# Products into unused banks on TensorE, between the last output projection and the first expert product, in a one-core transformer step

## The chip, the cores and the metric

The kernel is one program on one core of one Trainium2 chip. The metric is the device time of one execution in microseconds (us), as the median over the runs of a kernel. TensorE (PE in the profile) multiplies, VectorE (DVE) and ScalarE (ACT) work elementwise, GpSimd (POOL) does some elementwise work and the indirect transfers, and SyncE (SP) starts the transfers of weights.

## The reference

One layer of a hybrid attention model over 640 tokens (128 context, 512 latent), width 1024:

```
a  = attention(x * (1 + sc1) + sh1) @ w_out          # neighbourhood and differential heads
x  = layer_norm(ALPHA * x + g1 * a)
h  = x * (1 + sc2) + sh2
aff = softmax(h @ w_router)                          # (tokens, 16 experts)
g, idx = top_k(aff per expert, cap)                  # 64 latent + 16 context tokens per expert
y  = (silu(h[idx] @ w_gate) * (h[idx] @ w_up)) @ w_down * g
x  = layer_norm(ALPHA * x + g2 * scatter_add(y, idx))
```

The experts' weights are 528 chunks of 1 MB and take most of the time. What comes just ahead of them decides which 80 tokens each expert gets.

## The kernel before

The program has three blocks of code, one after the other, with a common end of each block for all engines. The first makes the modulation and the q/k/v projection. The second goes over five tiles of 128 tokens (END = 4 is the last): attention, output projection (`project`, L835), first layer norm, routing and the choice of tokens. The third goes over 16 experts, each with 33 pieces of 1 MB, and ends with the second layer norm.

Each engine runs its instructions in the order in which they stand in its function, and waits on semaphores there. For the last tile the second block ends like this.

- DVE (function `vector`): `normalise(END)` (L1122) signals `norm_done`. `share(END - 1)` (L1135) signals `aff_done`. Then two rounds of `pick` on the first half of the latent tokens (L1151 to L1153), `keep_shares(END - 1)` (L1146), `shift_logits(END)` (L1128, L1129), `share(END)`, `keep_shares(END)`, eight rounds of `pick` on the second half, and `merge()` (L1158 to L1168), which signals `spot_done`.
- PE: `turn_shares(END - 1)` (L859, waits for `aff_done`), `turn_norm(END)` (eight transposes, L785, wait for `norm_done`), `route(END)` (L851, eight products with 16 columns, wait for ACT), `turn_shares(END)` (L859), and after `spot_done` two small transposes (L926, L927) of the chosen tokens' weights and numbers.
- ACT: `modulate(END)` (L968) turns what `turn_norm` left in PSUM into the routing input, in eight steps. Then it takes the exponential for `share`.
- POOL: `start_sum(END)` (L712, L714) starts the sum of the second norm; it waits for `turn_norm(END)` through `t_ready`.

In the third block POOL fetches the first expert's 80 token rows by an indirect transfer (L1348), and the engines take turns: PE transposes four blocks (`turn_x(0, 0)`, L1375), ACT scales them (L1458) and copies them (L1461), DVE makes their low parts (`split_x`, L1522, signals `xsplit_done`); the same for `turn_x(0, 1)`. Piece 0 needs the first half of it and piece 1 the second:

```
if p < 2:
    eng.wait_ge(xsplit_done, 2 * e + half + 1)
out = ps[0:CAP, UP_BANKS[Q % 3], :]
eng.wait_ge(wh_done, n + 1)
```

A piece is eight products of a high weight part (L1404, L1405) and four of a low one (L1409), all 512 columns wide. ACT makes each high part (L1475) and DVE each low part (L1528) of the 1 MB chunks that SP loads into a ring of six. The unused PSUM banks are WIDE_BANK (7) at the end of the second block, from the moment when `wide_read` has counted its last reader, and bank 4 at the start of the third block.

Of the kernel before, what the change touches and what calls it, by code (L numbers as in the profile page):

```python
# [25 lines left out]
P = 128  # L26
# [51 lines left out]
def build(nc, a):  # L78
    ctx = ExitStack()
    with ctx:  # L80
        def sem(name):
            return ctx.enter_context(nc.semaphore(name))

        ring = ctx.enter_context(nc.sbuf_tensor("ring", [P, RING, CW], F32))
        ps = ctx.enter_context(nc.psum_tensor("ps", [P, 8, 512], F32))
# [7 lines left out]
        def take(n, dtype=F32):  # L93
            count[0] += 1
            return places[-1].enter_context(nc.sbuf_tensor(f"place{count[0]}", [P, n], dtype))[:, :]


        ident = take(P)
# [456 lines left out]
        wide_read = sem("wide_read")  # L555
# [17 lines left out]
        O_BANK, WIDE_BANK = 6, 7  # L573
        PARTS = ((0, 0, NAK), (1, NAK, 2 * NAK), (2, 2 * NAK, 2 * NAK + TOK), (3, 2 * NAK + TOK, 2 * NAK + 2 * TOK))
        STEPS = UNITS + 1
        END = TT - 1
# [53 lines left out]
        def turned(s):  # L630

            return OT if s < END else Pb[:, UNITS % 2, 0:D].rearrange("p (k t) -> p k t", k=KT)
# [13 lines left out]
        with nc.Block() as block:  # L646
# [92 lines left out]
            def _(eng):  # L739
# [41 lines left out]
                def turn_tile(name, s, half, src):  # L781
                    bank = turn_bank((name, s, half))
                    for c in range(4):
                        k = half * 4 + c
                        mm = eng.transpose(ps[:, bank, c * P:(c + 1) * P], src[:, k * P:(k + 1) * P], ident)  # L785
                    mm.then_inc(t_ready, 1)
# [32 lines left out]
                def project(s, half, js, bank=WIDE_BANK):  # L819

                    first, last = js[0] == 0, js[-1] == KT - 1
                    if first and s < END:
                        eng.wait_ge(t_copied, turn_no["o", s, 1] + 1)
                        if s or half:
                            eng.wait_ge(wide_read, 2 * s + half)
                        else:
                            eng.wait_ge(rows_copied, 1)
                    if s == END:
                        eng.wait_ge(t_copied, turn_no["o", s, 1 if first else 2] + 1)
                    for j in js:  # L830
                        c = 2 * half + j // HALF_K
                        if s == 0 and j % HALF_K == 0:
                            arrived(eng, "out", c)
                        w = ring[:, slot("out", c), (j % HALF_K) * 512:(j % HALF_K + 1) * 512]
                        mm = eng.matmul(ps[:, bank, :], turned(s)[:, j, :], w, start=(j == 0), stop=(j == KT - 1))  # L835
                        if s == END and j in LAST_PART:
                            mm.then_inc(out_used, 1)
                    if s < END and last:
                        mm.then_inc(half_ready, 1)

                def turn_norm(s):
                    eng.wait_ge(norm_done, s + 1)
                    for half in range(2):
                        turn_tile("x", s, half, x1[:, s % 3, :])

                def route(s, bank=O_BANK):
                    eng.wait_ge(t_copied, turn_no["x", s, 1] + 1)
                    if s >= END - 1:
                        eng.wait_ge(logits_read, s)
                    for j in range(KT):  # L850
                        mm = eng.matmul(ps[:, bank, R_COL:R_COL + E], h2T[:, j, :], wroute[:, j, :],  # L851
                                        start=(j == 0), stop=(j == KT - 1))
                    mm.then_inc(logit_ready, 1)

                def turn_shares(s, bank=O_BANK):
                    eng.wait_ge(aff_done, s + 1)
                    if s >= END - 1:
                        eng.wait_ge(shares_read, s)
                    eng.transpose(ps[0:E, bank, A_COL:A_COL + P], aff[:, ORDER[s], :], ident).then_inc(aff_turned, 1)  # L859
# [58 lines left out]
                route(END - 1, bank=1)  # L918
                project(END, 1, LAST_PART, bank=2)
                turn_shares(END - 1, bank=3)  # L920
                turn_norm(END)
                route(END, bank=1)
                turn_shares(END, bank=3)
                eng.wait_ge(spot_done, 1)
                eng.wait_ge(wide_read, 2 * END)
                eng.transpose(ps[0:CAP, WIDE_BANK, 0:E], best[0:E, 0:CAP], ident[0:E, 0:E])  # L926
                eng.transpose(ps[0:CAP, WIDE_BANK, E:2 * E], spotF[0:E], ident[0:E, 0:E]).then_inc(slots_turned, 1)  # L927

# [388 lines left out]
        def each_piece():  # L1317
            for e in range(E):
                for p in range(PIECES):
                    yield e, p, e * PIECES + p  # L1320

        with nc.Block() as block:
# [45 lines left out]
            def _(eng):  # L1368
                def turn_x(e, half):
                    eng.wait_ge(x_gathered[e % 2], 16 * (e // 2 + 1))  # L1370
                    if e or half:
                        eng.wait_ge(xsplit_done, 2 * e + half)
                    for k in range(HALF_K):
                        kk = half * HALF_K + k
                        mm = eng.transpose(ps[:, X_BANK, k * CAP:(k + 1) * CAP], Xg[0:CAP, e % 2, kk * P:(kk + 1) * P],  # L1375
                                           ident[0:CAP, 0:CAP])
                    mm.then_inc(x_turned, 1)

                def turn_h(Q):
# [5 lines left out]
                                           hid[0:CAP, Q % 2, f * P:(f + 1) * P], ident[0:CAP, 0:CAP])  # L1385
                    mm.then_inc(ht_ready, 1)

                turn_x(0, 0)
                turn_x(0, 1)
                for e, p, n in each_piece():  # L1390
                    b = n % SPLITS
                    if p < LAST:
# [14 lines left out]
                        for k in range(HALF_K):  # L1407
                            kk = half * HALF_K + k
                            mm = eng.matmul(out, xH[:, e % 2, kk, :], wL[:, b, k * 512:(k + 1) * 512],  # L1409
                                            start=False, stop=(kk == KT - 1))  # L1410
                    else:
                        c = p - LAST
# [11 lines left out]
                        for f in range(FPC):  # L1424
                            for d in range(2):
                                mm = eng.matmul(ps[0:CAP, 4 + d, :], hH[:, c * FPC + f, :],  # L1426
                                                wL[:, b, f * D + d * 512:f * D + (d + 1) * 512],
                                                start=False, stop=(c == NC_F - 1 and f == FPC - 1))
# [271 lines left out]
```

## Time and profile before

| what | value |
|---|---|
| median of 3 runs | 2014.1 us (2014.06 to 2016.98) |
| the profiled execution, its own time | 2017.34 us |
| its span, first to last instruction | 2015.5 us |
| TensorE busy | 1939.8 us, 96% of the span |
| VectorE busy | 1649.4 us, 82% |
| ScalarE busy | 1381.2 us, 69% |
| mean granted TensorE clock | 0.979 of full |

The span covers the instructions; the profiled execution took 1.84 us around it. "Granted clock" is the share of TensorE's full clock (2.4 GHz) that it was given in a stretch; 0.50 is 1.2 GHz. Times in the rows are counted from the start of the span.

### The profile page before, as it was taken

To read this page: it belongs to the slowest core of one execution; us is meant where nothing else is said; L and a number is where in the kernel's file an instruction comes from. 1 tells how busy PE (TensorE), PEld (TensorE's weight loads), DVE (VectorE), ACT (ScalarE), POOL (GpSimd) and SP (SyncE) were. 2 spreads that over 40 slices of the span, in tenths; PEclk is the share of its full clock that TensorE was granted. 3 is DMA by queue.
4 is the path that set the end of the run, shared out by engine and by line. 5 is a ranking of instruction groups with operands and counts; after the bars stand their busy time and mean duration, and the time that the engine had idled before them with its cause. 6 is when DMAs were issued, how large, how long until landed. Compare 5 with 4: busy or idle time off the path is not lost.

```text
span 2015.5 us, 25022 instructions
## 1 busy us (share of the span) xinstructions
PE 1939.8 (96%) x9564; PEld 1328.1 (66%) x9564; DVE 1649.4 (82%) x1629; ACT 1381.2 (69%) x1626; POOL 185.0 (9%) x98
## 2 busy tenths in 40 slices
PE   7999889994999999999999999999999999999998
PEld 7999766652666666666666666666666666666664
DVE  2766556676989889898989898988989898989896
ACT  3222256644787877778787878787777878787875
POOL 0000112121010101010101101010101010110100
PEclk9999889995999999999999999999999999999999
DMA  9544601134999999999999999999999999999994
GB/s 362 216 152 153 232 30 55 59 102 139 398 348 404 375 394 362 389 377 373 389 370 391 359 393 354 403 355 399 362 382 377 375 385 368 392 362 395 353 392 153
DMA packets 100997, 636.32 MB, mean 316 GB/s; under 512 B 11568, under 2 KB 19760, under 8 KB 28048
## 3 DMA queue, kind: packets, MB, share of 16 engines
q1 hardware_dynamic: 96048, 618.23, 78.7%
q0 software_dynamic: 4832, 16.50, 3.1%
q8 instruction: 77, 1.26, 0.2%
q14 instruction: 40, 0.33, 0.0%
HBM read 620.02 MB, written 13.88 MB: 315 GB/s over the span
## 4 chain that ended last, share of the span: by engine, by line
PE 75%; ACT 1%; DVE 0%; DMA 0%; issue 0%; DVEq 0%; ACTq 0%; POOLq 0%
PE ps L1405 16%; PE ps L1404 16%; PE ps L1409 16%; PE ps L1421 8%; PE ps L1422 8%; PE ps L1426 8%; PE ps L1384 1%; PE ps L1375 0%; DVE place L1579 0%; ACT place L1511 0%; DMA place<-x_rows,place 0%; ACT place L1458 0%; PE ps L1444 0%; ACT place L1514 0%; ACT L1514 0%
## 5 line engine op out<-in xcount | busy, mean ns | idle before, releaser
L1528 DVE TENSOR_TENSOR place<-ring,place 128x2048 fp32r<-128x2048 f32 x528 | 1226.8, 2336 | 146.5 <-ACT place L1475 143.2
L1475 ACT ACTIVATE place<-ring 128x2048 fp32r<-128x2048 f32 x528 | 1009.8, 1916 | 327.0 <-PE ps L1409 232.6
L1404 PE MATMUL ps<-place 128*80 128x512 f32 x1408 | 560.9, 398 | 0.0
L1405 PE MATMUL ps<-place 128*80 128x512 f32 x1408 | 555.5, 395 | 0.0
L1409 PE MATMUL ps<-place 128*80 128x512 f32 x1408 | 380.6, 391 | 0.0
L1409 PEld LDWEIGHTS ps<-place 128*80 128x80 f32 x1408 | 208.0, 148 | 115.6 <-issue 0.4
L1421 PE MATMUL ps<-place 128*80 128x512 f32 x704 | 280.5, 398 | 0.0
L1405 PEld LDWEIGHTS ps<-place 128*80 128x80 f32 x1408 | 209.1, 149 | 107.1 <-issue 0.5
L1404 PEld LDWEIGHTS ps<-place 128*80 128x80 f32 x1408 | 208.4, 148 | 105.3 <-issue 0.5
L1422 PE MATMUL ps<-place 128*80 128x512 f32 x704 | 277.1, 394 | 0.0
L1426 PE MATMUL ps<-place 128*80 128x512 f32 x704 | 190.4, 392 | 0.0
L1357 POOL TENSOR_TENSOR place<-place 80x1024 f32<-80x1024 f32 x15 | 52.6, 3506 | 1292.1 <-ACT place L1468 1292.1
L1426 PEld LDWEIGHTS ps<-place 128*80 128x80 f32 x704 | 104.2, 148 | 58.4
L1422 PEld LDWEIGHTS ps<-place 128*80 128x80 f32 x704 | 104.3, 148 | 53.6
L1421 PEld LDWEIGHTS ps<-place 128*80 128x80 f32 x704 | 104.1, 148 | 53.7
L945 ACT ACTIVATE place<-ps 128x384 f32<-128x384 f32 (+1 forms) x76 | 31.6, 441 | 76.8 <-PE ps L778 76.6
L293 PE MATMUL ps<-place 128*128 128x320 f32 x256 | 77.4, 317 | 5.1 <-ACT place L357 5.1
L451 DVE CUSTOM_DVE_ANT_0 place<-ring,place 128x1024 f32<-128x1024 f32 x64 | 78.4, 1224 | 1.9
L294 PE MATMUL ps<-place 128*128 128x320 f32 x256 | 77.2, 316 | 0.0
L1458 ACT ACTIVATE place<-ps,place 128x64 f32<-128x64 f32 (+1 forms) x256 | 73.7, 392 | 3.1 <-PE ps L1375 3.1
L835 PE MATMUL ps<-ring,place 128*128 128x512 f32 x160 | 71.8, 594 | 2.5 <-DVE place L1106 1.8
L378 ACT ACTIVATE place<-ps 128x320 f32<-128x320 f32 x32 | 12.3, 436 | 88.0 <-PE ps L298 88.0
(188 smaller groups left out, 1770.3 us busy)
## 6 DMA issues: line engine op xcount, KB each, us to landing
ring<-in_w_exp SPq DMA_DIRECT2D x528, 1024.0 KB, 7.0
ring<-in_w_late SPq DMA_DIRECT2D x16, 1024.0 KB, 10.9
ring<-in_w_in SPq DMA_DIRECT2D x12, 1024.0 KB, 6.9
ring<-in_w_ada SPq DMA_DIRECT2D x8, 1024.0 KB, 9.5
ring<-in_w_out SPq DMA_DIRECT2D x4, 1024.0 KB, 4.9
place<-in_near_bias SPq DMA_DIRECT2D x16, 256.0 KB, 3.1
ring<-in_xT SPq DMA_DIRECT2D x4, 640.0 KB, 7.7
place<-in_x SPq DMA_DIRECT2D x5, 512.0 KB, 6.8
```

Source lines behind the costliest of these rows:

```text
L293: eng.matmul(out, wh[:, k, cols], xH[:, k, t0:t1], start=(k == 0), stop=False)
L294: eng.matmul(out, wh[:, k, cols], xL[:, k, t0:t1], start=False, stop=False)
L451: ins = eng.tensor_tensor_reduce(junk, w[:, jj, :], silu_rows[:, v, :], 1.0, 0.0, ALU.mult, ALU.add, flat[:, 2 * (EARLY + j) + jj, v:v + 1])
L1404: eng.matmul(out, xH[:, e % 2, kk, :], w, start=(kk == 0), stop=False)
L1405: eng.matmul(out, xL[:, e % 2, kk, :], w, start=False, stop=False)
L1409: mm = eng.matmul(out, xH[:, e % 2, kk, :], wL[:, b, k * 512:(k + 1) * 512], start=False, stop=(kk == KT - 1))
L1421: eng.matmul(out, hH[:, c * FPC + f, :], w, start=(c == 0 and f == 0), stop=False)
L1422: eng.matmul(out, hL[:, c * FPC + f, :], w, start=False, stop=False)
L1426: mm = eng.matmul(ps[0:CAP, 4 + d, :], hH[:, c * FPC + f, :], wL[:, b, f * D + d * 512:f * D + (d + 1) * 512], start=False, stop=(c == NC_ ...
L1458: eng.activation(X32[:, k, s0:s1], ps[:, X_BANK, k * CAP + s0:k * CAP + s1], ACT.Identity, bias=gB[:, kk, v:v + 1], scale=gA[:, kk, v:v + ...
L1475: eng.activation(wH[:, n % SPLITS, :], ring[:, slot("exp", n), :], ACT.Copy).then_inc(wh_done, 1)
L1528: eng.tensor_tensor(wL[:, n % SPLITS, :], ring[:, slot("exp", n), :], wH[:, n % SPLITS, :].bitcast(F32), ALU.subtract).then_inc(chunk_used, 1)
```

## The change

Before, TensorE ran nothing between its instructions at this place. After, it runs products of the identity with whatever stands in some tile, into a bank that nobody reads. In the second block there are 4 products of 512 columns ahead of `turn_norm(END)`, 1 behind it and 12 behind `turn_shares(END)`; the wait for `wide_read` moves up from behind `spot_done` to ahead of the first of them. In the third block there are 14 products of 128 columns ahead of `turn_x(0, 0)` and 6 between it and `turn_x(0, 1)`. Nothing is removed, and no other engine has a new instruction.

```diff
                 turn_shares(END - 1, bank=3)
+                def stay_busy(n):
+
+                    for c in range(n):
+                        eng.matmul(ps[:, WIDE_BANK, :], ident, turned(END)[:, 0:4, :].rearrange("p k t -> p (k t)"),
+                                   start=True, stop=True)
+
+                eng.wait_ge(wide_read, 2 * END)
+                stay_busy(4)
                 turn_norm(END)
+                stay_busy(1)
                 route(END, bank=1)
                 turn_shares(END, bank=3)
+                stay_busy(12)
                 eng.wait_ge(spot_done, 1)
-                eng.wait_ge(wide_read, 2 * END)
                 eng.transpose(ps[0:CAP, WIDE_BANK, 0:E], best[0:E, 0:CAP], ident[0:E, 0:E])
...
+                for c in range(14):
+                    eng.matmul(ps[:, 4, 0:P], ident, ident, start=True, stop=True)
                 turn_x(0, 0)
+                for c in range(6):
+                    eng.matmul(ps[:, 4, 0:P], ident, ident, start=True, stop=True)
                 turn_x(0, 1)
```

On PE, the end of the second block reads before (L859 is `turn_shares`, L785 `turn_norm`, L851 `route`, L926 and L927 the two small transposes behind `spot_done`):

```order
L859 MATMUL ps<-place 16x128
L785 MATMUL ps<-place 128x128 x8
L851 MATMUL ps<-place 128x16 x8
L859 MATMUL ps<-place 16x128
L926 MATMUL ps<-place 80x16
L927 MATMUL ps<-place 80x16
```

And in the changed kernel, where L924 is `stay_busy` and L935 and L936 are the former L926 and L927:

```order
L859 MATMUL ps<-place 16x128
L924 MATMUL ps<-place 128x512 x4
L785 MATMUL ps<-place 128x128 x8
L924 MATMUL ps<-place 128x512
L851 MATMUL ps<-place 128x16 x8
L859 MATMUL ps<-place 16x128
L924 MATMUL ps<-place 128x512 x12
L935 MATMUL ps<-place 80x16
L936 MATMUL ps<-place 80x16
```

The first four products stand behind the first L859 and ahead of L785; one more stands ahead of L851 and twelve ahead of the small transposes.

On PE, the start of the third block reads before (L1375 is `turn_x`, L1404 the first expert product):

```order
L646 UNCONDITIONAL_BRANCH
L1367 UNCONDITIONAL_BRANCH
L1375 MATMUL ps<-place 128x80 x8
L1404 MATMUL ps<-place 80x512
L1405 MATMUL ps<-place 80x512
```

And in the changed kernel, where L1384 is `turn_x`, L1417 the first expert product, and L1398 and L1401 are new:

```order
L646 UNCONDITIONAL_BRANCH
L1376 UNCONDITIONAL_BRANCH
L1398 MATMUL ps<-place 128x128 x14
L1384 MATMUL ps<-place 128x80 x4
L1401 MATMUL ps<-place 128x128 x6
L1384 MATMUL ps<-place 128x80 x4
L1417 MATMUL ps<-place 80x512
```

Fourteen products now stand ahead of the first four transposes and six between the two groups of four.

## Rows read from the trace of the kernel before

**Rows 1.** Stretches (us): engine busy us (instructions), granted clock, DMA share, GB/s
```profile
500.00:1990.00 1490.00, 1490.00 (x6779) 964.04 (x6778) 1329.29 (x910) 1170.24 (x1161) 119.78 (x44) 1.00 0.97 376
```

**Rows 2.** Stretches, PE alone: length, busy, granted clock, DMA share, GB/s
```profile
400.00:450.00 50.00, 49.12 (x231) 1.00 0.27 85
450.00:455.75 5.75, 0.35 (x2) 0.83 0.88 323
455.75:491.10 35.35, 7.65 (x36) 0.50 0.26 71
```

**Rows 3.** PE in order of time: start, us, line, records, [idle before, releaser]
```profile
455.75 0.38 PE L859 MATMUL ps<-place 128*16 128x128 f32 x1 [5.40 <-DVE place L1135]
455.92 1.92 PE L785 MATMUL ps<-place 128*128 128x128 f32 x8
460.06 3.60 PE L851 MATMUL ps<-place 128*128 128x16 f32 x16 [2.23 <-ACT place L968]
465.09 0.38 PE L859 MATMUL ps<-place 128*16 128x128 f32 x1 [1.43 <-DVE place L1135]
480.32 0.24 PE L926 MATMUL ps<-place 16*80 16x16 f32 x1 [14.85 <-DVE place L1168]
...
486.30 0.80 PE L1375 MATMUL ps<-place 80*128 80x80 f32 x4 [5.66 <-DMA place<-x_rows,place]
490.62 0.77 PE L1375 MATMUL ps<-place 80*128 80x80 f32 x4 [3.53 <-DVE place L1522]
491.12 0.70 PE L1404 MATMUL ps<-place 128*80 128x512 f32 x1
...
495.60 0.40 PE L1404 MATMUL ps<-place 128*80 128x512 f32 x1
```

**Rows 4.** DVE and ACT in order of time, 454 to 495 us
```profile
463.76 0.17 DVE L1128 TENSOR_REDUCE place<-ps 128x1 f32<-128x16 f32 x1 [4.50 <-PE ps L851]
...
481.08 0.15 DVE L1259 COPY place<-ps 80x1 f32<-80x1 f32 x1
...
494.29 0.49 DVE L1522 TENSOR_TENSOR place<-place 128x320 fp32r<-128x320 f32 x1 [3.81 <-ACT place L1461]
...
457.10 2.91 ACT L968 ACTIVATE place<-ps,place 128x128 f32<-128x128 f32 x8 [2.80 <-PE ps L785]
```

**Rows 5.** PE, products of 512 and 128 columns and what follows, full clock
```profile
283.78 3.60 PE L835 MATMUL ps<-ring,place 128*128 128x512 f32 x8
287.22 1.28 PE L816 MATMUL ps<-place 128*128 128x128 f32 x10
288.42 0.70 PE L750 MATMUL ps<-place 64*128 64x256 f32 x4
...
427.37 1.86 PE L851 MATMUL ps<-place 128*128 128x16 f32 x16
...
438.35 0.27 PE L859 MATMUL ps<-place 128*16 128x128 f32 x1
...
438.68 1.29 PE L785 MATMUL ps<-place 128*128 128x128 f32 x8
439.81 7.03 PE L835 MATMUL ps<-ring,place 128*128 128x512 f32 x16
...
560.77 0.44 PE L1375 MATMUL ps<-place 80*128 80x80 f32 x4
```

**Rows 6.** Stretches: how the clock comes back, columns as in rows 1
```profile
494.00:494.50 0.50, 0.50 (x2) 0.25 (x2) 0.21 (x1) 0.50 (x2) 0.00 (x0) 0.50 1.10 459
494.50:495.00 0.50, 0.50 (x3) 0.31 (x2) 0.28 (x1) 0.50 (x1) 0.00 (x0) 0.75 1.06 442
```

**Rows 7.** Stretches, PE alone, columns as in rows 2
```profile
254.00:256.00 2.00, 0.49 (x2) 0.96 0.10 31
256.00:258.00 2.00, 1.94 (x14) 0.50 0.00 0
258.00:260.00 2.00, 2.00 (x10) 0.69 0.02 4
```

## The prediction, made before the changed kernel ran

> **What bounds the kernel now.** I read four views in this order: the stretches of the span, PE's instructions in order of time around the change, those of DVE and ACT in the same place, and then stretches of half a microsecond to two microseconds to see when TensorE's clock changes.
>
> The stretches say where time can be lost or won at all. From 500 to 1990 us PE is busy for 1490.00 of 1490.00 us at full clock [rows 1]. Whatever starts that phase earlier or later moves the end by the same amount, and nothing inside it is changed. So the question is only when the expert products begin to run back to back at full clock. The stretches of PE alone show the place of the change: up to 450 us PE is nearly full at clock 1.00, and in the 35.35 us from 455.75 to 491.10 it is busy for 7.65 us, all of them at clock 0.50, that is 1.2 GHz of 2.4 [rows 2].
>
> PE's own rows show who is waited for. PE idles 5.40 us until `share(END - 1)` lets the first L859 go. Right behind it, with no idle time, stands `turn_norm(END)` at 455.92: when PE gets there its data is ready. Then PE waits 2.23 us for ACT, 1.43 us for DVE, 14.85 us for the picking of tokens, 5.66 us for the fetched rows and 3.53 us for `split_x` [rows 3]. DVE and ACT show the other side of it: ACT starts `modulate(END)` at 457.10, 1.18 us after PE started to transpose, and DVE then idles 4.50 us until `route(END)` releases L1128 at 463.76 [rows 4]. From L1128 on, DVE works on one piece after the other up to the token numbers at 481.08 [rows 4], the fetch follows, and PE's next work starts at 486.30 [rows 3]. So the chain is: PE transposes, ACT modulates, PE routes, DVE picks, fetch, `turn_x` and `split_x` twice, products. PE's part of it, `turn_norm` and `route`, has no slack: what stands ahead of it delays the end.
>
> **The four products ahead of `turn_norm(END)`.** They do not stand in the 5.40 us hole. They stand behind the L859 at which PE was waiting, so PE reaches them only at 455.75 + about 0.15, when `turn_norm` could start. They are 512 columns of f32 with 128 rows, like L835. Eight records of L835 (the trace has two for each such product, so these are four products) start at 283.78 and the next work starts at 287.22: 3.44 us for four, 0.86 us each, at full clock [rows 5]. At 1.2 GHz that doubles, 6.9 us for four; this is an estimate from the same row. PE's clock is 0.50 there at the start [rows 2]. How soon does it come back? With PE working without a break from 490.62, it is back in the stretch 494.50 to 495.00, which has 0.75, so at 494.75: 4.1 us [rows 3, 6]. In another place PE works on from 256.06, right at the start of a stretch with 0.50, and the next one has 0.69, so full clock from 259.24: 3.2 us [rows 7]. With 4.1 us, the fillers take 3.44 + 4.1 / 2 = 5.5 us. The bounds are 3.44 us (clock back at once, which the row 0.50 speaks against) and 6.9 us (not back within the four). I take **+5.5 us** on the chain.
>
> **What the full clock gives back there.** After such a start the work behind it runs at up to full clock. `turn_norm` took 1.92 us; at full clock, from 438.68 to 439.81, 1.13 us to the next start and 1.29 by its own row [rows 3, 5]; ACT needs its first half only, so about 0.4 us comes back. `route` took 3.60 us and takes 1.86 at full clock: 1.7 us [rows 3, 5]. L859 took 0.38 and takes 0.27: 0.1 us [rows 3, 5]. Together at most **-2.2 us**. The lower bound of the gain is 0.4: PE idles again between `turn_norm` and `route`, because ACT's 2.91 us [rows 4] are longer than the one filler of 0.86, and a clock that had been full fell to 0.50 near 256.0 after a stretch with 0.49 us of work in 2.00 [rows 7]. Here the filler fills about half of the hole, so I take the whole 2.2 and keep 0.4 for the range.
>
> **The products that are hidden.** The one behind `turn_norm` costs 0.86 to 1.7 us in a wait for ACT of 2.23 us. The twelve behind `turn_shares(END)` cost 12 x 0.86 = 10.3 us at full clock, and 12.4 with 4.1 us at half, under 14.85 us of picking [rows 3, 5]; all at half clock they would be 20.6 and stand out by 5.8. The fourteen of 128 columns are like L816: ten records, five products, from 287.22 to 288.42, 0.24 us each [rows 5]; 3.4 us at full clock and 6.7 at half, under a hole that begins near 481.6 (PE can leave the block once DVE has ended at 481.23) and ends at 486.30, 4.7 us [rows 3, 4]. With the clock coming back on the way they take about 5, so up to some tenths can stand out. The six behind `turn_x(0, 0)` cost 1.4 to 2.9 us under 3.53. I cost all of these at nothing; what is queued behind each is the next transposes alone, and if the cover were gone, every filler would be paid at its price. POOL's two products of `start_sum(END)` begin a few microseconds later, still under the picking, and no engine waits for them.
>
> **What they give back.** `turn_x` has four transposes in 0.80 and 0.77 us, and at full clock 0.44: 0.36 + 0.33 = 0.7 us, both on the chain [rows 3, 5]. Then the products. At half clock piece 0 runs from 491.12 to 495.60, though `split_x` for piece 1 is done at 494.78 [rows 3, 4]. Full clock makes piece 0 shorter by more than that, but piece 1 still waits for the second `split_x`. So the products give at most 495.60 - 494.9 = 0.7 us, not the 1.8 us that 3.6 us at half clock cost. The two small transposes give about 0.1. Together at most 1.5 us, at least nothing; PE idles between the groups of fillers, so the clock may be gone for some of it. I take **-1.0 us**.
>
> **A page against a row.** The same four transposes L1375 last 0.80 us in the stretch with clock 0.50 and 0.44 us where it is 1.00 [rows 2, 3, 5]. The Trainium skill, "TensorE: Matmul & The Clock Gate", section "Part 4: PE-mode transpose", says that the full clock doesn't engage for transposes. By that rule the 0.4 us of `turn_norm` and the 0.7 us of `turn_x` would not come back and the sum would be 1.1 us higher. The trace does not agree here, and the row decides.
>
> **The sum.** 5.5 - 2.2 - 1.0 = **+2.3 us**. The profiled execution took 2017.34 us, so its like would take 2019.6. It lies 3.2 us above the median of the runs shown (2014.1); against that median the sum gives 2016.4 us. The difference is 0.11%. About 0.2%, here 4 us, is what a measurement of this kernel can tell from no change.
>
> **The rivals.**
> First, *slower, by half clock on the routing chain*. The four fillers cost 6 to 6.9 us because the clock comes back late or not within them, and it falls again while ACT modulates, so `route` still takes 3.60. For it: the hole behind `turn_norm` and [rows 7]. Against it: 4.1 and 3.2 us in the rows for the return. Price: 6.9 - 0.4 = 6.5, less 0.5 to 1 from the third block, +5.7, so 2019.8 us. It decides if the fillers cost over 4 us more than all that comes back.
> Second, *the clock pays for the fillers*. The four cost near 3.44 us, and 2.2 + 1.5 come back: -0.3 us, 2013.8 us, which is no measurable change either. To be faster by 4 us, the fillers would have to be in the 5.40 us hole, and they are not. The Trainium skill, same page, "Part 1: The HAM clock gate", says that the throttled clock is the default and that activity releases it; by that rule this rival is what the fillers are for. The rows agree on the direction (clock 0.50 after the idle time, 1.00 in the full phase).
> Third, *fillers stick out of their cover*: the twelve at half clock all along, 20.6 us under 14.85, +5.8 on top of the first rival, about +12, 2026 us. Against it: a stream of 20 us with no full clock, where [rows 6, 7] show 4.1 and 3.2.
> Fourth, *nothing happens*: the fillers don't raise the clock, and something hides them. Nothing hides the first four, since PE goes from L859 to L785 without idle time [rows 3]; I give it nothing of its own.
>
> **How the numbers follow.** The sum's own case (+1 to +4): 0.58, range 2015 to 2018. The clock pays (-0.5 to +1): 0.13. Slower by half clock (+4 to +6.5): 0.26. Fillers out of their cover: 0.03. The range leaves out the last one and the edge of the second, and goes from 2014.0 to 2020.6. Within 0.2%: 0.58 + 0.13 = 0.71, less 0.02 that scatter of the runs (2014.06 to 2016.98) may show as faster, 0.69. Slower: 0.26 + 0.03 = 0.29. Faster: 0.02.
>
> **What the changed profile would show.** Eight records of L924 between L859 and L785, lasting 5 to 6 us from about 455.9, with the granted clock turning from 0.50 to 1.00 inside them. ACT's first L968 is later by that, `route` takes nearer 1.86 than 3.60 us, and L1128 on DVE starts 3 to 4 us later than 463.76. PE still idles ahead of the L935 transposes (some 2 us) and ahead of both groups of `turn_x`. Piece 1 starts with a short wait on L1522. The expert phase has the same length. It would be wrong if L785 started no later than before, if PE had no idle time ahead of L935, or if the expert phase itself changed.

## The result, and the profile after

The changed kernel took 2019.99 us (median of 18 runs, 2016.98 to 2021.87), the kernel before 2016.41 us in its 18 runs (2012.28 to 2019.10). The ratio is 1.0017, with a 95% interval of 1.0011 to 1.0024: about 3.4 us slower. The interval leaves out 1, so the loss is real, and it lies inside the 0.2% (here 4 us) that the prediction took as the bound of "no change". The median of the kernel before was 2014.1 us when the prediction was made, from three runs; the 18 runs put it 2.3 us higher.

The profiled execution of the changed kernel took 2016.98 us with a span of 2015.2 us, 0.3 us less than the span before. It still holds the loss. The part of the program ahead of the change took 4.05 us less in this execution, 451.70 us up to the last L859 and not 455.75 [rows 3]. So I compare from that L859 on. TensorE's rows after the change, in order of time, with the same columns as in [rows 3]:

```profile
451.70 0.38 PE L859 MATMUL ps<-place 128*16 128x128 f32 x1 [5.39 <-DVE place L1144]
451.88 5.87 PE L924 MATMUL ps<-place 128*128 128x512 f32 x8
457.59 1.04 PE L785 MATMUL ps<-place 128*128 128x128 f32 x8
458.46 1.02 PE L924 MATMUL ps<-place 128*128 128x512 f32 x2
461.26 1.96 PE L851 MATMUL ps<-place 128*128 128x16 f32 x16 [1.77 <-ACT place L977]
464.63 0.38 PE L859 MATMUL ps<-place 128*16 128x128 f32 x1 [1.42 <-DVE place L1144]
464.81 13.10 PE L924 MATMUL ps<-place 128*128 128x512 f32 x24
479.87 0.21 PE L935 MATMUL ps<-place 16*80 16x16 f32 x1 [1.97 <-DVE place L1177]
479.94 0.19 PE L936 MATMUL ps<-place 16*80 16x16 f32 x1
481.27 6.17 PE L1398 MATMUL ps<-place 128*128 128x128 f32 x28 [1.15 <-PEq L646]
487.28 0.44 PE L1384 MATMUL ps<-place 80*128 80x80 f32 x4
487.56 1.54 PE L1401 MATMUL ps<-place 128*128 128x128 f32 x12
491.25 0.47 PE L1384 MATMUL ps<-place 80*128 80x80 f32 x4 [2.14 <-DVE place L1535]
...
495.15 0.46 PE L1417 MATMUL ps<-place 128*80 128x512 f32 x1 [0.67 <-DVE place L1535]
```

PE still waits 5.39 us at the first L859, and then the eight records of L924, four products, run where L785 ran before. L785 comes 5.89 us behind L859 and not 0.17. The 5.40 us wait is as empty as it was.

VectorE's first routing instruction after the change, L1137, the former L1128:

```profile
463.32 0.17 DVE L1137 TENSOR_REDUCE place<-ps 128x1 f32<-128x16 f32 x1 [8.10 <-PE ps L851]
```

It stands 11.62 us behind L859; before it was 463.76 - 455.75 = 8.01 [rows 3, 4]. VectorE's idle time there is now 8.10 us and was 4.50.

The granted clock, PE alone (length, busy, clock, DMA share, GB/s):

```profile
454.00:456.00 2.00, 2.00 (x3) 0.50 0.37 137
456.00:457.00 1.00, 1.00 (x3) 0.78 0.01 4
457.00:458.00 1.00, 1.00 (x6) 1.00 0.00 0
...
462.00:464.00 2.00, 1.22 (x11) 0.82 0.00 0
464.00:466.00 2.00, 1.37 (x3) 0.50 0.60 119
...
482.00:484.00 2.00, 2.00 (x12) 0.50 0.22 35
484.00:486.00 2.00, 2.00 (x11) 0.50 0.37 129
486.00:488.00 2.00, 2.00 (x16) 0.71 0.39 100
```

Full clock comes back at 456.4, 4.6 us into the fillers (0.78 in the stretch 456 to 457 is 0.44 us at half and the rest at full). It is lost again at 463.3, just behind the routing products. It comes back under the twelve fillers, and it is at half once more when the third block's fillers start.

For the whole stretch I use one number per kernel: from the last L859 to the first product of the final sums, L1440 before and L1453 after. Their rows, in two fences, before and after:

```profile
1989.96 1.02 PE L1440 MATMUL ps<-place 128*128 128x512 f32 x2
```
```profile
1989.59 1.02 PE L1453 MATMUL ps<-place 128*128 128x512 f32 x2
```

Before it is 1989.96 - 455.75 = 1534.21 us, after 1989.59 - 451.70 = 1537.89 us: 3.68 us longer. It does not contain what varies ahead of L859, and it agrees with the 3.4 us of the timed runs. Below I call it the stretch. Nearly all of it is the expert phase, which did not change: from the first product of piece 1 to the end of the stretch it is 1989.96 - 495.60 = 1494.36 us before and 1989.59 - 495.15 = 1494.44 after, and between 1494.1 and 1494.6 in all fourteen profiles. So differences of a few tenths of a microsecond between stretches say nothing by themselves.

### The profile page after: what moved, and what is told of

Its sections match the earlier page's. It is cut to its first block, busy times and chain, and to the rows that moved or that the text cites. A ratio compares the mean times of both kernels' runs of the same rounds, so it can differ in the third digit from the quotient of the medians.

```text
span 2015.2 us, 25169 instructions
## 1 busy us (share of the span) xinstructions
PE 1958.6 (97%) x9638; PEld 1337.0 (66%) x9638; DVE 1649.1 (82%) x1629; ACT 1380.3 (68%) x1626; POOL 184.8 (9%) x98
## 4 chain that ended last, share of the span: by engine, by line
PE 75%; ACT 1%; DVE 0%; issue 0%; DVEq 0%; ACTq 0%
PE ps L1418 16%; PE ps L1417 16%; PE ps L1422 16%; PE ps L1434 8%; PE ps L1435 8%; PE ps L1439 8%; PE ps L1393 1%; PE ps L1384 0%; DVE place L1592 0%; ACT place L1524 0%; PE ps L1398 0%; ACT place L1471 0%; PE ps L1457 0%; ACT place L1527 0%; ACT L1527 0%; ACT place L1522 0%
## 5 line engine op out<-in xcount | busy, mean ns | idle before, releaser
L1417 PE MATMUL ps<-place 128*80 128x512 f32 x1408 | 560.0, 398 | 0.7 <-DVE place L1535 0.7
L1417 PEld LDWEIGHTS ps<-place 128*80 128x80 f32 x1408 | 208.0, 148 | 106.1 <-DVE place L1535 1.1
```

The costliest lines, as they stand in the source:

```text
L1417: eng.matmul(out, xH[:, e % 2, kk, :], w, start=(kk == 0), stop=False)
```

## The experiments

All kernels but the two with a wait on GpSimd differ from the changed kernel only in how many fillers stand where; with fillers in the hole, the wait for `wide_read` moves up with them. "Stretch" is from one profiled execution each, and the granted clock can fall and return at other places in another execution of the same code (shown further down). The ratio is over the timed runs; where the table has none, the kernel was timed once.

| kernel | fillers: hole, ahead of L785, ahead of L851, under picking; third block | stretch, us (against before) | ratio to before, 95% |
|---|---|---|---|
| before | none | 1534.21 | |
| after | 0, 4, 1, 12; 14, 6 | 1537.89 (+3.68) | 1.0017 (1.0011 to 1.0024) |
| four_only | 0, 4, 0, 0; 0, 0 | 1537.98 (+3.77) | 1.0020 (1.0011 to 1.0029) |
| no_four | 0, 0, 1, 12; 14, 6 | 1533.78 (-0.43) | 0.9995 (0.9986 to 1.0004) |
| in_hole | 4, 0, 1, 12; 14, 6 | 1531.13 (-3.08) | 0.9989 (0.9980 to 0.9998) |
| third_only | 0, 0, 0, 0; 14, 6 | 1534.38 (+0.17) | 1.0003 (0.9994 to 1.0012) |
| eight | 0, 8, 1, 12; 14, 6 | 1541.29 (+7.08) | 1.0030 (1.0020 to 1.0041) |
| twenty | 0, 0, 1, 20; 14, 6 | 1537.12 (+2.91) | - |
| third_eight | 0, 0, 0, 0; 8, 6 | 1533.94 (-0.27) | - |
| hole_no_third | 4, 0, 1, 12; 0, 0 | 1534.10 (-0.11) | 0.9993 (0.9983 to 1.0003) |
| tuned | 6, 0, 2, 16; 10, 10 | 1531.33 (-2.88) | 0.9990 (0.9978 to 1.0001) |
| fitted | 6, 0, 2, 14; 8, 10 | 1533.17 (-1.04) | 0.9989 (0.9981 to 0.9998) |
| clear_no_third | 4, 0, 1, 12; 0, 0, and a wait on GpSimd | 1532.60 (-1.61) | - |
| clear_port | 6, 0, 2, 14; 8, 10, and a wait on GpSimd | 1530.73 (-3.48) | 0.9986 (0.9977 to 0.9995) |

### The four alone, and the change without them

The kernel four_only, against the changed kernel:

```diff
                 stay_busy(4)
                 turn_norm(END)
-                stay_busy(1)
                 route(END, bank=1)
                 turn_shares(END, bank=3)
-                stay_busy(12)
...
-                for c in range(14):
-                    eng.matmul(ps[:, 4, 0:P], ident, ident, start=True, stop=True)
                 turn_x(0, 0)
-                for c in range(6):
-                    eng.matmul(ps[:, 4, 0:P], ident, ident, start=True, stop=True)
```

> Only the four products of 512 columns ahead of the last tile's transposes are kept; the other 33 fillers are gone. If the four alone make the loss (my theory): they take 5 to 6.5 us, counted from the last L859 ahead of them; the routing products shorten by up to 1.7 us and L1137 on VectorE starts about 3.6 us later than before, counted from the same L859; without fillers behind it the third block runs at half clock as before, so the first product of piece 1 starts 3 to 4 us later, and the time is 3 to 4 us over before. If the load of all fillers together makes the loss (rival), this kernel is within 1 us of before.

It has the whole loss: ratio 1.0020 (4 us), stretch +3.77 us. The rival in the expectation, the load of all fillers together, is out. TensorE's rows:

```profile
455.53 0.38 PE L859 MATMUL ps<-place 128*16 128x128 f32 x1 [5.40 <-DVE place L1142]
455.70 6.13 PE L924 MATMUL ps<-place 128*128 128x512 f32 x8
461.67 1.04 PE L785 MATMUL ps<-place 128*128 128x128 f32 x8
465.34 1.96 PE L851 MATMUL ps<-place 128*128 128x16 f32 x16 [2.63 <-ACT place L975]
```

The four cost 5.97 us here (455.70 to 461.67), and the transposes and routing products behind them run at full clock: 1.04 us for 1.92 and 1.96 for 3.60 [rows 3].

The kernel no_four is the complement:

```diff
                 eng.wait_ge(wide_read, 2 * END)
-                stay_busy(4)
                 turn_norm(END)
                 stay_busy(1)
```

> The four are left out, the 1, 12, 14 and 6 are kept. My theory: nothing on the routing chain, so L1137 starts as before (8.0 us behind the last L859 of tile END - 1, 1 us less if the clock is up); the fourteen at half clock take 6 us and start the first transposes of the third block up to 1.4 us late, and full clock gives the same back by piece 1; the time is within 1.5 us of before. Rival, the load of the fillers or their weight in the third block: 3 us or more over before.

Ratio 0.9995, stretch -0.43 us: the other 33 fillers make no loss. The two kernels together show that the four are the cause. The routing chain gained more in this kernel than the stretch shows: its routing products ran at full clock without the four.

```profile
459.84 1.96 PE L851 MATMUL ps<-place 128*128 128x16 f32 x16 [0.51 <-ACT place L976]
```

L1136, VectorE's first routing instruction in this kernel, came 461.91 - 455.54 = 6.37 us behind L859 and not 8.01. Where the gain went is told under the collision.

### Twice the four

```diff
-                stay_busy(4)
+                stay_busy(8)
```

> Eight in place of four ahead of the last tile's transposes, the rest as in the change. If what stands ahead of the transposes is paid in full: the first four cost 5.7 us as in the change, the next four 3.44 us at full clock, so the transposes start 9.1 to 9.4 us behind L859's end in place of 5.9, piece 1 starts 3.4 us later than in the change (46.9 us behind L859), and the time is 6.5 to 7.5 us over before. Rival, a fixed cost of the extra work: no further loss.

```profile
451.95 9.30 PE L924 MATMUL ps<-place 128*128 128x512 f32 x16
...
498.63 0.46 PE L1417 MATMUL ps<-place 128*80 128x512 f32 x1 [0.67 <-DVE place L1535]
```

Piece 1 starts 498.63 - 451.77 = 46.86 us behind L859 (the first L859 of this trace is at 451.77), as expected, and the stretch is 3.40 us longer than in the changed kernel. The timed runs say 1.0030, 6 us, a little under the 6.5 to 7.5 expected. Four more products at full clock cost their own 3.44 us [rows 5], one for one.

### The four in the hole

```diff
+                eng.wait_ge(wide_read, 2 * END)
+                stay_busy(4)
                 turn_shares(END - 1, bank=3)
...
-                eng.wait_ge(wide_read, 2 * END)
-                stay_busy(4)
                 turn_norm(END)
```

> All fillers of the change are kept, but the four stand ahead of the L859 that waits 5.4 us for VectorE, not behind it. They start at full clock and take 3.4 us in that wait, so they cost nothing; the clock stays up, the eight transposes and the routing products run at full clock, and L1137 starts about 2.1 us earlier than before against L859. The third block gives 0 to 1 us. In all 2 to 3 us under before. Rival, fillers cost time wherever they stand: no faster than before.

Same fillers, same number, but ahead of the L859 that waits and not behind it:

```profile
448.15 1.96 PE L835 MATMUL ps<-ring,place 128*128 128x512 f32 x4
449.95 3.60 PE L923 MATMUL ps<-place 128*128 128x512 f32 x8
455.51 0.28 PE L859 MATMUL ps<-place 128*16 128x128 f32 x1 [1.96 <-DVE place L1144]
455.63 1.66 PE L785 MATMUL ps<-place 128*128 128x128 f32 x8
457.08 1.91 PE L923 MATMUL ps<-place 128*128 128x512 f32 x2
459.50 1.96 PE L851 MATMUL ps<-place 128*128 128x16 f32 x16 [0.51 <-ACT place L977]
...
479.50 4.99 PE L1398 MATMUL ps<-place 128*128 128x128 f32 x28 [1.15 <-PEq L646]
```
```profile
454.00:456.00 2.00, 0.49 (x4) 0.98 0.93 393
456.00:458.00 2.00, 2.00 (x9) 0.50 0.71 164
```

The wait at L859 goes from 5.4 to 1.96 us and L859 comes no later behind VectorE's L1144. The four take 3.6 us, since the clock is still full. Ratio 0.9989, stretch -3.08 us: this kernel is faster than before. Between the two places of the same four products lie 6.76 us of stretch (1537.89 - 1531.13).

One step of the expectation failed. The clock did not stay up: it fell to half near 455.9, after the 1.96 us wait, so the transposes took 1.66 us and not 1.04, and it was back only at 459.3, just ahead of the routing products. L1137 came 461.57 - 455.51 = 6.06 us behind L859, 1.95 us earlier than before. The rest of the 3.08 us comes from the third block, where the fourteen took 4.8 us (479.50 to 484.33) and not 6.0.

The four alone in the hole were not run, and how much of the 1.95 us is theirs is open. In no_four, without them, the routing products ran at full clock too and L1136 came 1.64 us earlier than before. In the kernel twenty below, which has the same code up to there, they ran at half clock, and it came at 8.02 us as before.

### The cover under the picking

```diff
-                stay_busy(4)
                 turn_norm(END)
...
-                stay_busy(12)
+                stay_busy(20)
```

> None ahead of the last tile's transposes, and twenty in place of twelve under the picking of tokens. The twenty take 17.2 us at full clock and about 19.5 with the return of the clock, under a wait of 15 us. If cover is what makes fillers free: the transposes behind them start 4 to 5 us late, and piece 1 starts 43 to 44 us behind L859 in place of 39.3. Rival, PE's idle time is free whatever stands there: 39.3.

```profile
464.91 18.73 PE L924 MATMUL ps<-place 128*128 128x512 f32 x40
483.57 0.21 PE L934 MATMUL ps<-place 16*80 16x16 f32 x1
```

This is the kernel in which the clock was still at half in the routing products, behind the same instructions as in no_four:

```profile
459.72 3.60 PE L851 MATMUL ps<-place 128*128 128x16 f32 x16 [0.52 <-ACT place L976]
```

PE reaches the small transposes 483.57 - 464.73 = 18.8 us behind the second L859 (464.73 here), where the picking takes 15.2 (480.32 - 465.09 [rows 3]). They stand out by 3.6 us, and the stretch is 3.34 us longer than in no_four, which has twelve. (0.36 us of that is not the twenty's: the second L859 came that much later than in no_four, 464.73 - 455.40 = 9.33 us behind the first, against 8.97.) Piece 1 was 42.5 us behind L859, under the 43 to 44 expected: the third block's fourteen started at full clock behind the twenty, took 3.4 us and held up nothing, which gave 1.3 us back, and part of that was lost when the clock fell in piece 0. Here, too, fillers were free up to the end of the wait, and past it they were paid at their own length, until a later wait took part of it up.

### The third block alone

```diff
-                stay_busy(4)
                 turn_norm(END)
-                stay_busy(1)
                 route(END, bank=1)
                 turn_shares(END, bank=3)
-                stay_busy(12)
```

> Only the 14 and the 6 products of the third block. My theory, from the trace of the change: the 14 take 6.0 us at half clock and end after the gathered rows have landed, so the first L1384 is up to 1.4 us late; the four transposes at full clock give 0.7 us and piece 1 starts by the second L1535 instead of by a slow piece 0, another 0.7; net 0 within 0.5 us, no difference from before. Rival: the clock given back is worth the 1.8 us that half clock costs the products, 1.5 us or more under before.

```profile
478.26 6.23 PE L1395 MATMUL ps<-place 128*128 128x128 f32 x28 [1.14 <-PEq L646]
484.33 0.44 PE L1381 MATMUL ps<-place 80*128 80x80 f32 x4
```

Here the last L859 of tile END - 1 is at 452.25. The first transposes come 32.08 us behind it and not 30.55 [rows 3]: the fourteen hold them up by 1.5 us, because at half clock they take 6.07 us. Full clock then gives the 1.5 us back by piece 1. Ratio 1.0003, stretch +0.17: nothing, as expected.

The kernel third_eight has eight in place of the fourteen.

```diff
-                for c in range(14):
+                for c in range(8):
```

> Only the third block's fillers, eight in place of fourteen ahead of the first transposes and six behind them. At half clock the eight take 3.4 us and end before the gathered rows land, so the first L1384 is not late (30.5 us behind the last L859, 32.1 with fourteen). Theory A: the clock then comes back during the fillers behind it, and piece 1 starts up to 1 us earlier than before (38.9 to 39.9 behind L859). Theory B: with the shorter stream the clock stays at half and piece 1 starts as before, 39.85.

```profile
484.37 0.79 PE L1381 MATMUL ps<-place 80*128 80x80 f32 x4 [0.83 <-DMA place<-x_rows,place]
484.96 2.84 PE L1398 MATMUL ps<-place 128*128 128x128 f32 x12
488.70 0.77 PE L1381 MATMUL ps<-place 80*128 80x80 f32 x4 [0.89 <-DVE place L1532]
```
```profile
488.00:490.00 2.00, 1.30 (x6) 0.50 0.83 254
490.00:492.00 2.00, 2.00 (x6) 0.50 1.01 422
492.00:494.00 2.00, 2.00 (x9) 0.84 0.90 377
```

The transposes are not late (484.37 - 453.78 = 30.59), but the clock stays at half until 492.6 and they take 0.79 and 0.77 us. Piece 1 starts 493.59 - 453.78 = 39.81 us behind L859, as before (39.85): theory B. The stretch, -0.27, differs only behind it, in the expert phase. From a half clock, in these executions, fourteen bought full clock at the price of what it gave, and eight bought nothing.

### Four in the hole, without the third block's fillers

The kernel hole_no_third is in_hole without the third block's 14 and 6.

```diff
-                for c in range(14):
-                    eng.matmul(ps[:, 4, 0:P], ident, ident, start=True, stop=True)
                 turn_x(0, 0)
-                for c in range(6):
-                    eng.matmul(ps[:, 4, 0:P], ident, ident, start=True, stop=True)
```

> Four fillers in the hole, then 1 and 12 as in the change, and none of the third block's 14 and 6. Theory: the third block's fillers bring nothing by piece 1, so the token numbers come 2 us earlier than before against L859, the third block runs at half clock as in before, and piece 1 starts 37.5 to 38 us behind L859 (before 39.85, four in the hole with the third block's fillers 36.69). Rival, the third block's fillers have no effect at all once the clock is up: 36.7.

The third block went as the theory has it: transposes at 0.80 and 0.77 us again. But the stretch was 1534.10, no better than before, where the expectation comes to 1531.9 to 1532.4 (37.5 to 38 us and the 1494.4 of the expert phase). It left something open: L1137 came 6.69 us behind L859, 1.3 us earlier than before, and yet the second L859 came 9.82 us behind the first, 0.5 us later than before (465.09 - 455.75 = 9.34 [rows 3]). (The clock fell inside the routing products here, which took 2.78 us, where the same code took 1.96 in in_hole.)

### Fitting the fillers, and a collision

The kernel tuned, against in_hole:

```diff
-                stay_busy(4)
+                stay_busy(6)
                 turn_shares(END - 1, bank=3)
                 turn_norm(END)
-                stay_busy(1)
+                stay_busy(2)
...
-                stay_busy(12)
+                stay_busy(16)
...
-                for c in range(14):
+                for c in range(10):
...
-                for c in range(6):
+                for c in range(10):
```

> Six fillers of 512 columns in the 5.4 us hole ahead of the last L859, two behind the eight transposes, sixteen under the picking, ten and ten of 128 columns in the third block. If only fillers that stand in a hole and fit into it help: the six take 5.2 us and end before L859's wait does, the clock is full from there to the experts, the first transposes of the third block start with no delay behind the gathered rows, and piece 1 starts some 0.3 to 0.7 us earlier against L859 than in the kernel with four in the hole (36.69 us behind it): 3.5 to 4 us under before. If sixteen or two stick out, the gain is under 3 us.

The stretch is 1531.33, 0.2 us above in_hole, and the ratio 0.9990. The sixteen end just as the picking does, 15.64 us behind the second L859 and not 15.2, so 0.4 us is lost there. The expected gain of 0.3 to 0.7 us over in_hole did not come, and the timed runs gave 2 us under before and not 3.5 to 4. What six in the hole did was to leave a wait of only 0.28 us at L859: the clock stayed full through the transposes behind it, 1.05 us in tuned, fitted and clear_port, for 1.66 in in_hole. The kernel fitted has fourteen and eight in place of sixteen and ten:

```diff
-                stay_busy(16)
+                stay_busy(14)
...
-                for c in range(10):
+                for c in range(8):
                     eng.matmul(ps[:, 4, 0:P], ident, ident, start=True, stop=True)
                 turn_x(0, 0)
```

> Six fillers in the hole, two behind the transposes, fourteen (not sixteen) under the picking, eight and ten in the third block, so that each group ends before its wait does even if the clock has fallen. If the sixteen cost the 0.4 us that they stood out, the stretch from the last L859 to the final sums (1534.2 us before, 1531.1 with four in the hole, 1531.3 with sixteen) is 1530.5 to 1531.0; the time is 2.5 to 4 us under before. If fitting brings nothing more, 1531.1 or above.

It went the other way: 1533.17, where 1530.5 to 1531.0 was expected, and 2.2 us under before by the timed runs and not 2.5 to 4. The rows of VectorE show where, behind the routing products (L1144 is the last instruction of `share(END)`):

```profile
461.13 0.17 DVE L1137 TENSOR_REDUCE place<-ps 128x1 f32<-128x16 f32 x1 [2.60 <-PE ps L851]
461.34 0.23 DVE L1138 TENSOR_SCALAR place<-ps,place 128x16 f32<-128x16 f32 x1
461.95 0.16 DVE L1143 RECIPROCAL place<-place 128x1 f32<-128x1 f32 x1 [0.38 <-ACT place L984]
462.15 2.36 DVE L1144 TENSOR_SCALAR place<-place 128x16 f32<-128x16 f32 x1
```
```profile
459.72 2.34 POOL L712 TENSOR_TENSOR place<-place 128x1024 f32<-128x1024 f32 x1 [4.25 <-DMA x_rows<-place]
462.14 2.34 POOL L714 TENSOR_TENSOR place<-place 128x1024 f32<-128x1024 f32 x1
```

The four instructions in the first fence are VectorE's, the two in the second GpSimd's, of the same kernel. L1144 works on 16 columns and takes 0.23 us in the changed kernel. Here it takes 2.36 us. It starts at 462.15, 0.01 us behind GpSimd's L714, and ends at 464.51, 0.03 us behind L714's end at 464.48. The same in hole_no_third: L1144 took 2.06 us and ended at 463.81, L714 at 463.78. And in no_four: 1.53 us, to 464.46, against 464.43. So the gain of the faster routing products pulled `share(END)` forward onto `start_sum(END)`, and VectorE stood until GpSimd was done. In in_hole L1144 missed it: it started at 462.58, 0.18 us ahead of the end of L712, and took 0.23. Tuned has the same code as fitted up to this place, and there L1144 met only the end of L712 and took 0.43 us. Against L859 it began 0.24 us later in fitted, where the clock fell inside the routing products (2.20 us for 1.96), and L712 ended 0.25 us earlier. So the fillers that fitted leaves out did not cause the collision; it lay between two executions. The Trainium skill, "SBUF — State Buffer", section "Who interferes with whom", says that VectorE and GpSimd share a port pair, that VectorE's `tensor_scalar` can need it, and that whoever comes second is blocked until the other's instruction ends. The ends 0.03 us apart agree with it.

To test it, clear_port is fitted with GpSimd's last sum waiting for the shares:

```diff
                     eng.wait_ge(t_ready, turn_no["x", s, 1] + 1)
+                    if s == END:
+                        eng.wait_ge(aff_done, END + 1)
                     eng.wait_ge(ln_scaled, 2)
```

> The kernel with six, two, fourteen, eight and ten fillers, and one wait more: GpSimd starts its two products for the last tile's sum (L712, L714) only when VectorE has signalled aff_done for the last tile. Theory: in the kernel without that wait the last L1144 on VectorE took 2.36 us in place of 0.23 because it began beside GpSimd's L714 and ended with it. With the wait it takes 0.23, the stretch from the last L859 to the final sums is 1530.9 to 1531.2 us (1533.17 without the wait, 1534.21 before the change), and the time is 3 to 4 us under before. Rival, something else held L1144 (for one, a late ScalarE): it stays above 1 us and the stretch at 1533.

```profile
461.79 0.23 DVE L1146 TENSOR_SCALAR place<-place 128x16 f32<-128x16 f32 x1
```

What was L1144 is L1146 on VectorE here and takes 0.23 us. The stretch is 1530.73, 2.44 us under fitted and 3.48 under before; the ratio is 0.9986 (0.9977 to 0.9995), 2.8 us, just under the 3 to 4 expected. The rival, a late ScalarE, would have left L1146 long. Of the kernels here it has the shortest stretch and the lowest ratio, but the timed runs cannot tell it from in_hole (0.9989) or from fitted itself (0.9989). How often the collision happens over many executions is therefore not shown.

The kernel clear_no_third is hole_no_third with the same two lines added:

> Four fillers in the hole, 1 and 12 as in the change, none in the third block, and the same wait on GpSimd. Theory: L1144 takes 0.23 us in place of 2.06, and the stretch from the last L859 to the final sums is 1532.3 us in place of 1534.1; what is left against 1531.1, the same kernel with the third block's 14 and 6, is what those are worth after a full clock: 1.1 us. If the clock falls before the routing products in this run, up to 1.5 us more.

L1146 takes 0.23 us, and the stretch is 1532.60. What is left to in_hole's 1531.13 is 1.5 us, where 1.1 was expected: that much the third block's fillers were worth in this pair of executions, and nothing in third_only and in the changed kernel. The difference lies in the clock under the fourteen. It was back 3.7 us after they began in in_hole (at 483.2) and 5.9 us after in the changed kernel (at 487.2). Both have the same twelve fillers ahead of them, so the twelve do not explain it; what does is open.

## Why the prediction held, point by point

**The place.** The prediction's main point was that the four do not stand in the 5.40 us hole but behind the instruction that waits in it. The profile after, four_only, no_four and in_hole all show it.

**The four fillers.** Predicted +5.5 us, from 3.44 us at full clock and 4.1 us until it is back. Measured 5.71 us (451.88 to 457.59), with the clock back after 4.6 us, and 5.97 us in four_only. The prediction's own sum with 4.6 us gives 3.44 + 2.3 = 5.7. The mechanism was right and the size 0.2 us low.

**What the full clock gives back to routing.** Predicted at most -2.2, and all of it taken. Measured: L1137 came 3.61 us later behind L859, so 5.72 - 3.61 = 2.1 us came back. The clock was full through `route` (1.96 us) and fell just behind it, so the 0.1 us of the second L859 (0.38 us again) was not given back.

**The hidden products.** The one and the twelve were hidden: PE idled 1.77 and 1.97 us behind them. The fourteen were not, against the sign that PE would idle ahead of both groups of `turn_x`: L1384 at 487.28 has no wait ahead of it. The prediction named 6.7 us for them at half clock and took "about 5", of which "some tenths" might stand out. They took 6.01 us, all but the last 0.1 us at half clock, and the first transposes came 35.58 us behind L859 in place of 30.55, 1.4 us more than the 3.6 us that came in with the chain.

**What the third block gives.** Predicted -1.0 us, measured +0.07: 3.61 us at L1137 became 3.68 at the end of the stretch. This is the term that was mis-sized. Its gains were there: 0.36 and about 0.3 us of transposes, and piece 1 waited 0.67 us for `split_x` in place of being held by a slow piece 0, as the prediction said. Together they made up for the 1.4 us and for no more. third_only shows the same zero alone.

**The sum.** Predicted +2.3 us (0.11%), measured 3.4 us by the ratio and 3.7 us by the stretch. Of the difference, 1.1 us is the third block and 0.3 us the first part. The 2016.4 us stood on a median of three runs that 18 runs put 2.3 us higher. Both errors have the same sign: the measured 2019.99 us lies above the 2015 to 2018 of the sum's own case and 0.6 us inside the range, whose upper end was there for the rival of half clock. The difference, +3.4, lies inside the +1 to +4. That it stayed under the 4 us of "no change" had 0.6 us to spare, so that much of the outcome was luck.

**The rivals.** Half clock on the routing chain: not seen in the changed kernel. The clock pays for the fillers: not in this place, but in_hole shows that it pays once they are moved. Fillers out of their cover: not with the twelve, but with the fourteen (1.4 us), and shown with twenty. That transposes don't run at full clock: against it stand the eight in 1.04 us for 1.92, and four in 0.44 for 0.80.

**GpSimd.** The prediction said of `start_sum(END)` that no engine waits for it. In the changed kernel that holds; L714 ended at 463.53 and L1144 began at 464.34. In four of the kernels where routing got faster and was not delayed it does not hold: the last `share` ran into `start_sum(END)` and waited 1.3 to 2.1 us in no_four, hole_no_third and fitted, and 0.2 us in tuned.

## What to carry to other kernels

A filler product belongs in front of the instruction that waits, not behind it: on an engine that runs in order, the kernel with the four in the one place was 3.7 us slower than before, and with the four in the other, all other fillers being the same, 3.1 us faster. Where the clock is at half when the hole begins, as in the third block of the changed kernel, count the group at half clock, and make it end before what it covers. Gains of 2 to 3 us in 2016 are near what the timed runs resolve here, and the same code showed half and full clock in two executions, so compare more than one profile before building on one. When a chain gets shorter, look at what it now runs beside; here a 0.23 us instruction took 2.36 because it had moved onto GpSimd's.

## What the runs showed of the hardware

- In third_eight the granted clock was 0.50 through the eight fillers of 128 columns (3.8 us), a break of 0.83 us and another 3.4 us of transposes and fillers (484.37 to 487.80). In third_only and in the changed kernel it was 1.00 at the end of fourteen fillers, some 6 us without a break.
- The clock fell from full to half in in_hole near 455.9 us: TensorE had been idle for 1.96 us and then worked for 0.4.
- The same code had its routing products at full clock in no_four (1.96 us) and at half in twenty (3.60 us).
- A multiplication of VectorE on 128x16 elements in SBUF was held 2.13, 1.83 and 1.30 us beside a GpSimd product, each time to within 0.03 us of that product's end. The reduction from PSUM (L1137), the subtraction from PSUM (L1138) and the reciprocal (L1143), which stand ahead of it beside GpSimd's work too, kept their 0.17, 0.23 and 0.16 us.
- The part ahead of the change, the same code in all kernels, took from 451.70 to 455.75 us up to the last L859 in the fourteen profiled executions, a spread larger than the whole effect of the change. Why it varies was not tested.
